# Routing's shares behind the first gather, the second memory's rows scaled ahead of the last outputs

**Profile.** How to read it: one execution, slowest core, us unless ns; L and a number is a source line. 1 busy time by engine, 2 the same in 40 slices (tenths; PEclk the granted TensorE clock), 3 DMA queues, 4 the chain that set the end, 5 groups by cost and what they waited for, 6 DMA issues and landing times.

```text
span 1423.5 us, 16025 instructions
## 1 busy us (share of the span) xinstructions
PE 1257.0 (88%) x6660; PEld 677.1 (48%) x6660; DVE 389.8 (27%) x979; ACT 227.1 (16%) x467; POOL 66.0 (5%) x119
## 2 busy tenths in 40 slices
PE   6999999999999999989999998565699999966656
PEld 5886654445444444445565554121246666422212
DVE  1792311211211121131562232010036334210002
ACT  3022200110011001121261120000014313000001
POOL 0000000000000000000321100000013201000000
PEclk9999899999999999999999999878899999987788
DMA  8954679999999999998503279999996044899996
GB/s 269 389 213 145 236 298 416 422 422 420 422 422 420 421 422 420 422 397 333 178 24 119 89 288 422 422 421 421 420 392 251 31 148 170 344 422 421 421 422 267
DMA packets 89350, 462.63 MB, mean 325 GB/s; under 512 B 13578, under 2 KB 15804, under 8 KB 39612
## 3 DMA queue, kind: packets, MB, share of 16 engines
q1 hardware_dynamic: 88988, 460.52, 80.7%
q10 hardware_dynamic: 288, 1.05, 0.2%
HBM read 460.49 MB, written 1.05 MB: 324 GB/s over the span
## 4 chain that ended last, share of the span: by engine, by line
PE 38%; issue 34%; DMA 19%; DVE 4%; SPq 2%; ACT 2%; POOL 1%; POOLq 0%; DVEq 0%
PE psum L625 36%; DMA weight_ring<-w_up 9%; DMA weight_ring<-w_down 6%; SPq L561 2%; DMA weight_ring<-w_gate 2%; DMA moe_spare_slot<-w_down 2%; PE psum L1814 1%; PE psum L705 1%; ACT columns L755 1%; PE psum L735 1%; POOL l_head_stats L2358 1%; ACT normed_rows L2282 0%; DVE r_affinityT L2650 0%; DMA shape_constants<-constants 0%; DVE r_top L2649 0%
## 5 line engine op out<-in xcount | busy, mean ns | idle before, releaser
L625 PE MATMUL psum<-weight_ring,moe_slots 128*64 128x512 f32 (+1 forms) x1664 | 336.3, 654 | 50.9 <-DMA weight_ring<-w_up 33.3
L625 PEld LDWEIGHTS psum<-weight_ring,moe_slots 128*64 128x64 f32 (+1 forms) x1664 | 98.0, 132 | 230.6 <-issue 228.5
L625 PE MATMUL psum<-weight_ring,moe_hiddenT 128*64 128x512 f32 (+1 forms) x744 | 170.5, 646 | 25.9 <-DMA moe_spare_slot<-w_down 19.8
L625 PE MATMUL psum<-weight_ring,columns 128*128 128x512 f32 (+2 forms) x416 | 151.0, 521 | 0.7 <-ACT columns L755 0.7
L625 PE MATMUL psum<-columns,weight_ring 128*128 128x256 f32 x576 | 127.3, 382 | 2.5 <-ACT columns L755 2.5
L625 PEld LDWEIGHTS psum<-columns,weight_ring 128*128 128x128 f32 x576 | 110.3, 192 | 18.0 <-ACT columns L755 2.0
L1516 ACT ACTIVATE slots_out_high<-psum,moe_slot_weight 128x512 fp32r<-128x512 f32 x48 | 32.9, 687 | 524.9 <-PE psum L625 524.9
L1476 DVE TENSOR_TENSOR moe_gated<-moe_gated,psum 128x512 f32<-128x512 f32 x24 | 25.1, 1044 | 318.0 <-PE psum L625 318.0
L625 PEld LDWEIGHTS psum<-weight_ring,columns 128*128 128x128 f32 x416 | 76.2, 193 | 70.1 <-issue 68.0
L625 PEld LDWEIGHTS psum<-weight_ring,moe_hiddenT 128*64 128x64 f32 (+1 forms) x744 | 49.5, 132 | 117.0 <-issue 113.8
L625 PE MATMUL psum<-moe_pick,normed_rows 128*128 128x128 f32 x768 | 95.2, 285 | 4.6 <-DVE moe_pick L1444 4.6
(11 more groups left out here) (274 smaller groups left out, 1232.9 us busy)
## 6 DMA issues: line engine op xcount, KB each, us to landing
weight_ring<-w SPq DMA_DIRECT2D x155, 1024.0 KB, 17.9
weight_ring<-w_up SPq DMA_DIRECT2D x64, 1024.0 KB, 23.8
weight_ring<-w_down SPq DMA_DIRECT2D x42, 1024.0 KB, 26.5
weight_ring<-w_gate SPq DMA_DIRECT2D x40, 1024.0 KB, 26.0
weight_ring<-w_in SPq DMA_DIRECT2D x18, 1024.0 KB, 14.0
moe_spare_slot<-w SPq DMA_DIRECT2D x18, 1024.0 KB, 17.6
moe_spare_slot<-w_down SPq DMA_DIRECT2D x15, 1024.0 KB, 26.7
squares<-w SPq DMA_DIRECT2D x9, 1024.0 KB, 19.5
```

Of the source, the lines that this page charges most:

```text
L625: return c.pe.matmul(o, lhsT, rhs, start=start, stop=stop)
```

**Starting point.**

- time, median of 3 (lowest to highest): 1425.6 us (1423.77 to 1426.11)
- profiled execution: time / span: 1424.76 / 1423.5 us
- mean granted TensorE clock: 0.944
- TensorE busy: 1257.0 us (88%)
- VectorE busy: 389.8 us (27%)
- ScalarE busy: 227.1 us (16%)
- GpSimd busy: 66.0 us (5%)
- DMA: 462.63 MB, mean 325 GB/s

**Task.**

```python
p_group = softmax(t @ w_route_group + b_route_group)
g_idx = argmax(p_group); p_sel = p_group[g_idx]
le_sel = (t @ w_route_expert + b_route_expert).reshape(-1, 4, 8)[g_idx]
top_v, top_i = top_k(softmax(le_sel), 2)
top_w = top_v / sum(top_v)                       # the two shares
combine = p_sel * one_hot(g_idx * 8 + top_i) @ top_w
for e in range(32):                              # D=1024, FF=512
    out += combine[:, e] * ((silu(t @ w1[e]) * (t @ w3[e])) @ w2[e])
...
x = rmsnorm(x + out)
# second block, layer l: keys and values of the memory
kv = rms_norm(mem, ln_mem_kv[l]) @ w_mem_kv[l]
```

**Modification.** In the routing, VectorE forms the one-hot rows, their sum and the mask of chosen experts directly behind the two indices, then the positions. The shares (exponential's sum, reciprocal, products) and the largest count move to a function that runs behind the first mask of the gather; TensorE waits for the count, set behind the shares, before it first reads them. The useless products fall from 16 to 10. At the end of the first expert stage, ScalarE and VectorE scale the second memory's rows at the start of the last turn, ahead of the last outputs. The scaled rows lie in `squares`, so its slot isn't given back for loads of the last six experts.

```diff
--- before.py
+++ after.py
@@ -251,7 +251,9 @@
             self.held.append(last[slot])
             turns[slot] += 1
             last[slot] = n
-            if now is None or slot != OUT_SLOT[now]:
+
+            late = now == 0 and slot == SQUARES and name[2] >= E1 - 6
+            if now is None or slot != OUT_SLOT[now] and not late:
                 free.append((n, slot))
 
     def first(self, *name):
@@ -1173,7 +1175,7 @@
     r = c.r1
     c.pe.wait_ge(*c.small_loaded)
     tensor_route(c, 4, ("ffn", 0), 0, GROUPS + E1).then_inc(c.logits, 1)
-    tensor_warm(c, 0, 16)
+    tensor_warm(c, 0, 10)
     tensor_positions(c, 0, E1, r.chosen)
     mm(c, c.psum[:, 6, 0:E1], c.ones, r.chosen[:, 0, :], True, False)
     mm(c, c.psum[:, 6, 0:E1], c.ones, r.chosen[:, 1, :], False, True).then_inc(c.most_sum, 1)
@@ -1241,26 +1243,44 @@
     settle(vec.tensor_copy(r.idxf[:, :, 1, :], r.idx[:, :, 1, :]))
     vec.tensor_tensor(r.ex[:, :, :], r.top[:, :, 1, 0:2], r.top[:, :, 1, 0:1].to_broadcast([P, TT, 2]),
                       ALU.subtract).then_inc(c.expert_shift, 1)
+    for t in range(TT):
+        for j in range(2):
+            last = vec.tensor_scalar(r.one_hot[:, t, j, :], c.iota[:, 0:8], r.idxf[:, t, 1, j:j + 1], None, ALU.is_equal)
+    settle(last)
+    settle(vec.tensor_tensor(r.les[:, :, :], r.one_hot[:, :, 0, :], r.one_hot[:, :, 1, :], ALU.add))
+    for t in range(TT):
+        last = in_groups(r, t, r.chosen, r.les[:, t, :], vec)
+    last.then_inc(*c.chosen_in.next(0))
+    vector_positions(c, 0, E1, r.chosen, r.off, r.pos)
+
+
+def in_groups(r, t, dst, src, vec):
+
+    group = r.gsel[:, t, 0:GROUPS].unsqueeze(2).to_broadcast([P, GROUPS, PER_GROUP])
+    return vec.tensor_tensor(dst[:, t, :].rearrange("p (g e) -> p g e", g=GROUPS),
+                             src.unsqueeze(1).to_broadcast([P, GROUPS, PER_GROUP]), group, ALU.mult)
+
+
+def vector_shares(c):
+
+    r, vec = c.r1, c.vec
+
+    def settle(last):
+        last.then_inc(*c.v_own.next())
+        vec.wait_ge(*c.v_own.all())
+
     vec.wait_ge(c.expert_exp, 1)
     settle(vec.tensor_reduce(r.gmax[:, :, 0:1], r.ex[:, :, :], AX.X, ALU.add))
     settle(vec.reciprocal(r.gmax[:, :, 1:2], r.gmax[:, :, 0:1]))
     settle(vec.tensor_tensor(r.gmax[:, :, 2:3], r.gmax[:, :, 1:2], r.gmax[:, :, 3:4], ALU.mult))
     settle(vec.tensor_tensor(r.ex[:, :, :], r.ex[:, :, :], r.gmax[:, :, 2:3].to_broadcast([P, TT, 2]), ALU.mult))
-    for t in range(TT):
-        for j in range(2):
-            last = vec.tensor_scalar(r.one_hot[:, t, j, :], c.iota[:, 0:8], r.idxf[:, t, 1, j:j + 1], None, ALU.is_equal)
-    settle(last)
     settle(vec.tensor_tensor(r.c8[:, :, :, :], r.one_hot[:, :, :, :],
                              r.ex[:, :, :].unsqueeze(3).to_broadcast([P, TT, 2, 8]), ALU.mult))
-    vec.tensor_tensor(r.c8[:, :, 0, :], r.c8[:, :, 0, :], r.c8[:, :, 1, :], ALU.add)
-    settle(vec.tensor_tensor(r.one_hot[:, :, 0, :], r.one_hot[:, :, 0, :], r.one_hot[:, :, 1, :], ALU.add))
-    for t in range(TT):
-        group = r.gsel[:, t, 0:GROUPS].unsqueeze(2).to_broadcast([P, GROUPS, PER_GROUP])
-        for dst, src in ((r.wts, r.c8), (r.chosen, r.one_hot)):
-            last = vec.tensor_tensor(dst[:, t, :].rearrange("p (g e) -> p g e", g=GROUPS),
-                                     src[:, t, 0, :].unsqueeze(1).to_broadcast([P, GROUPS, PER_GROUP]), group, ALU.mult)
-    last.then_inc(*c.chosen_in.next(0))
-    vector_positions(c, 0, E1, r.chosen, r.off, r.pos)
+    settle(vec.tensor_tensor(r.c8[:, :, 0, :], r.c8[:, :, 0, :], r.c8[:, :, 1, :], ALU.add))
+    for t in range(TT):
+        last = in_groups(r, t, r.wts, r.c8[:, t, 0, :], vec)
+    last.then_inc(*c.v_own.next())
+    vec.wait_ge(*c.v_own.all())
     vec.wait_ge(c.most_sum, 1)
     settle(vec.tensor_reduce(r.most[:, 0:1], c.psum[:, 6, 0:E1], AX.X, ALU.max))
     vec.tensor_copy(c.most_int[:, :], r.most[:, 0:1]).then_inc(c.most_known, 1)
@@ -1421,6 +1441,9 @@
         if q < n:
             tensor_halves(c, s, "up", q, tensor_wide(c, s, UP, q))
             pe.wait_ge(*c.silu.of(m, q))
+            if m == 0 and q == 0:
+
+                pe.wait_ge(c.most_known, 1)
             tensor_pick(c, s, q)
         if s.ahead == 1 and q + 1 < n:
             tensor_gather(c, s, q + 1)
@@ -1458,9 +1481,14 @@
 def vector_experts(c, s):
     vec, m, n = c.vec, s.m, s.n
     vector_build_pick(c, s, 0)
+    if m == 0:
+        vector_shares(c)
     vector_gain(c, s, 0)
     vector_build_pick(c, s, 1)
     for q in range(n + 2):
+        if m == 0 and q == n + 1:
+            vec.wait_ge(*squares_free(c))
+            vector_scale(c, ("memory", 2), memory_rows(c, 2), c.normed_memory)
         if q >= 2:
             for half in range(2):
                 cs = slice(half * 512, (half + 1) * 512)
@@ -1489,8 +1517,6 @@
             vector_gain(c, s, q + 1)
         if q + 2 < n:
             vector_build_pick(c, s, q + 2)
-    if m == 0:
-        vector_scale(c, ("memory", 2), memory_rows(c, 2), c.normed_memory)
     for half in range(2):
         vec.wait_ge(*c.scattered.of(m, n - 1, half))
         cs = slice(half * 512, (half + 1) * 512)
@@ -1503,6 +1529,9 @@
 def scalar_experts(c, s):
     act, m, n = c.act, s.m, s.n
     for q in range(n + 2):
+        if m == 0 and q == n + 1:
+            act.wait_ge(*squares_free(c))
+            scalar_scale(c, ("memory", 2), memory_rows(c, 2), c.normed_memory)
         if q >= 2:
             act.wait_ge(*c.first_half.of(m, q - 2))
             act.wait_ge(*c.pick_kept.of(m, q - 2))
@@ -1526,8 +1555,12 @@
             act.activation(s.gated[:, :].rearrange("p (j n) -> p n j", j=KF),
                            c.psum[:, GATE, :].rearrange("p (n j) -> p n j", j=KF),
                            ACT.Silu).then_inc(*c.silu.next(m, q))
-    if m == 0:
-        scalar_scale(c, ("memory", 2), memory_rows(c, 2), c.normed_memory)
+
+
+def squares_free(c):
+
+    last = max(n for n in range(c.weights.first("memory", 2)) if c.weights.slot[n] == SQUARES)
+    return c.used, c.weights.used_after[last]
 
 
 def memory_rows(c, l):
```

**Outcome.** Run time went down by 0.53%.

| | before | after |
|---|---|---|
| time, median of 4 (lowest to highest) | 1425.09 us (1423.77 to 1426.11) | 1416.57 us (1415.29 to 1416.82) |
| profiled execution: time / span | 1424.76 / 1423.5 us | 1416.82 / 1415.5 us |
| mean granted TensorE clock | 0.944 | 0.949 |

The ratio is 0.9947, with a 95% interval of 0.9935 to 0.9959: the kernel became faster, by about 7.5 us. The same two kernels in 11 and 22 executions on another occasion gave 1418.44 against 1423.4 us, ratio 0.9964 (0.9952 to 0.9975), about 5.1 us. Both belong to the result; the part on the reasons says what lies between them.

A forecast was written before the change was run, and what follows sets the result against it. The prediction took TensorE to set the time in the first expert stage, with idle stretches before the first gather and behind the last scatter. 3.0 + 3.2 = 6.2 us gave 1419.4 us, range 1415.8 to 1423.2.

The forecast's parts named there:

- second term: End of the first expert stage: scaling the memory's rows earlier removes TensorE's wait before turning the memory, net 3.2 us.
- routing's term: Routing ahead of the first gather: positions come about 2.5 us earlier and the count's 0.55 us goes, 3.0 us.
- the 0.8 us given back: Last expert outputs: scaling from 618.0 to 622.5 holds ScalarE's output copies, due at 620.7, losing about 0.8 us.
- whatever the branch and the issue gap keep: Behind the last scatter: the branch and the issue gap may keep some more of the gain; no size given.
- a better clock: Hand-over behind the last scatter: better clock may return some of what is lost; no size given.
- first term: Routing ahead of the first gather: shorter VectorE chain and ten warming products start the gather 3.0 us earlier.
- the 3.2 us of the hand-over: Between the last scatter and the memory's keys: TensorE's wait for ScalarE's scaled rows removed, net 3.2 us.

**Why the prediction was right on the sum and wrong on its second term.**

**The main cause of the gain is the routing.** It alone took 1418.39 us beside 1422.94 us, ratio 0.9972 (0.9960 to 0.9983), about 4.0 us; the whole change, timed again in many executions, gave ratio 0.9964 (0.9952 to 0.9975), about 5.1 us. The scaling alone gave 0.9997 (0.9988 to 1.0006). The intervals of the routing alone and of the whole change overlap, so no run shows that the scaling adds to it.

**The routing's term was sized right.** Its 3.0 us lie in the interval of the routing alone, 2.4 to 5.7 us. The forecast had the gather start 3.0 us earlier, by a shorter VectorE chain and six warming products fewer. Measured from the start of the warming run, the gather begins 12.37 us (before) or 11.91 us (old routing, another execution) behind it, and 9.04 to 9.06 us behind it in every execution of the new routing with ten warming products: 2.9 to 3.3 us gained. The two executions of the old routing do not differ in VectorE's steps but in how long the warming run took, 10.05 or 9.59 us. The forecast that the warming run was as much in the way as VectorE's chain held: with the steps moved but sixteen products kept, the gather began 11.09 us behind, 0.5 us of it by the moved steps and the rest by a faster warming run (9.31 us), and the kernel took 1422.15 us beside 1422.94, ratio 0.9993 (0.9983 to 1.0004), no clear gain; removing six products opened 2.0 us more. Six products fewer with the old VectorE chain was not run; in the trace before, the mask was done at 173.18 and TensorE's count of positions began at 174.46, so that alone could have gained at most about 1.3 us. With ten products VectorE's chain sets the pace: the count began 7.0 us behind the start of the warming run whether that run took 4.56 or 6.98 us. The moved shares and count hid under the gather, done at 175.06 in the profile, ahead of the first slots at 175.43.

**That it carries to the end was right too.** The shift of 5.20 us at the first gate product is 5.20 us at the last down product 436 us later, since TensorE waits for no load in that stage (its only wait between them is one of 0.4 us for VectorE).

**The step that failed is the 3.2 us for the wait ahead of turning the memory.** The prediction took ScalarE's scaling to be what holds the memory's keys, so that the wait of 3.20 us for the scaled rows would be saved whole. It also set the 0.8 us given back, and whatever the branch and the issue gap keep, off against a better clock, with no row for that. In the changed kernel the wait turned into an idle stretch of 3.80 us, in which TensorE waits for nothing that the profile shows:

```profile
PE psum L627 <- issue: 3.8, 1, 3.8
PE psum L627 <- DVE slots_out_low L1496: 1.6, 1, 1.6
```

These are TensorE's waits of 600 to 640 us in the kernel after. What fixes its end is seen from TensorE's own branch on the largest expert count. That branch in the view of its line (1582 before, 1615 after; duration in ns, then its start in us):

```profile
L1582 PEldq COMPARE_BRANCH  x1: 353/353/353, 627.5 to 627.5; - x1
```

```profile
L1615 PEldq COMPARE_BRANCH  x1: 445/445/445, 623.0 to 623.0; - x1
```

From the branch to the first work past the stretch it was 6.3 us before (633.83), 6.5 us in the changed kernel (629.46) and again in its repetition, 6.4 us with the scaling alone, and 6.2 us with the new routing and sixteen products. So the old wait of 3.20 us lay inside a longer stretch behind the branch and did not set its end; taking the wait away only moved turning products ahead of that end. With the routing alone no such stretch shows: the turning, held by the old wait, ran until 7.4 us behind the branch, past the point where the stretch ends elsewhere.

With the overflow path's branch and code left out the stretch vanished, the keys started 12.53 us behind the last down product instead of 16.40, and the kernel took 1412.68 us, ratio 0.9929 (0.9909 to 0.9950). ScalarE issues the load of the final norm's gain, 5.0 us long in the trace, ahead of the columns that the keys need; with that issue moved behind them, the columns were ready 1.78 us sooner and the keys did not move (gap 3.75 us, ratio 0.9964). So the gap belongs to TensorE's own instruction stream behind the branch. The Trainium skill, page "Runtime: NRT & Kernel Launch", section "Instruction fetch mechanics", says that a branch taken to a target outside the instructions held near the engine must wait for a fetch of the target. The vanishing of the gap with the branch agrees, its place does not: four, five or sixteen turning products from behind the branch run before TensorE stands. No run separates a fetch from other costs of the branch, so what TensorE waits for stays open.

**What was left of the second term went into slower keys.** From the last down product to the first key product: 17.97 us before, 17.98 with the routing alone, 16.40 to 16.47 with the whole change. From the same point to the first value product: 32.70 before, 31.90 with the routing alone, 32.00 and 32.08 with the whole change, 33.97 with the scaling alone. Against the kernel before, 0.6 to 0.7 us are left at the values; against the routing alone, nothing. With the routing alone the low clock (granted 0.50, the level of 1.2 GHz) fell on the sixteen turning products, which took 3.60 us, and the 64 key instructions took 14.08 us; with the whole change, in both profiled executions, the turning took 1.91 us and the keys 15.77. The low clock costs 1.69 us in either place; it moved from the turning, ahead of the keys, onto the keys. Without the branch, neither was slow (1.91 and 14.08 us). The slow products came behind an idle stretch in every kernel with the branch, but not always behind the longest: with the scaling alone the clock had fallen already behind a wait of 2.30 us, and TensorE stood its 3.82 us later.

**The 0.8 us given back were right.** The forecast was that the scaling, held up by the load of the memory, would in turn hold ScalarE's last output copies. The memory landed at 615.9, 26.9 us behind its issue at 589.0 (26.8 forecast), and the scaling ran until 620.4. The output copy, due at 618.5 (623.68 - 5.20), began at 620.29, 1.8 us late; the last scatter came 0.97 us later than the shift alone would have it.

**Why the first comparison showed 7.5 us** (1425.09 against 1416.57 us, ratio 0.9947). The profiled pair differs by 8.0 us of span, and 3.3 of them do not come from moved work. The gather took 5.44 us before and 3.81 after, 1.63 us. But with the old routing code and the scaling alone it took 3.81 us behind the same idle stretch of 1.28 us, and with the new code 5.44 in one execution and 5.29 in another. So neither the code nor that idle stretch decides the clock there. A side effect of the change is not excluded: in those two slow executions with ten warming products TensorE had also waited 1.03 and 2.43 us for the mask, ahead of the count of positions, and at most 0.24 us in the three fast ones; but the kernel before was slow with no such wait. What decides stays open. The rest lies in the routing of the last layer, 550 us past the changed code. Its routing products and what stands around them, kernel before and kernel after:

```profile
1198.56 4.56 PE L625 MATMUL psum<-route_weights,columns 128*128 128x16 f32 x32 [0.26 <-ACT columns L755]
...
1206.09 4.62 PE L625 MATMUL psum<-shape_constants 128*128 128x256 f32 x16
...
```

```profile
1192.13 3.74 PE L627 MATMUL psum<-route_weights,columns 128*128 128x16 f32 x32 [0.26 <-ACT columns L757]
...
1198.02 4.63 PE L627 MATMUL psum<-shape_constants 128*128 128x256 f32 x16
...
```

The distance between the two starts is 7.53 us before and 5.89 after, 1.64 us for the same instructions (5.72 to 6.19 us in six other profiled executions, one of them with the old routing code), and the granted clock falls to 0.63 and 0.69 in two stretches of 5 us there before, to 0.86 and 0.79 after. The Trainium skill, page "TensorE: Matmul & The Clock Gate", section "What's actually happening", says that the clock gate knows only half and full rate. This case agrees: in the changed kernel the stretches of 2 us read 0.50 from 164 to 168 us and 1.00 from 170 us on, and a value between only where the clock changes, 0.69. Whether the whole of the difference between ratio 0.9947 (4 executions of each) and 0.9964 (11 and 22) is this scatter stays open; the two intervals overlap.

So the time came out inside the range by a right first term, a second term that was almost nothing, and clock levels that happened to help in the first comparison. The second term's luck was the width of the range: it reached from 2.4 to 9.8 us of gain and held the routing alone too. Taken by the repeated ratio, 5.1 us stand against 6.2 forecast; taken by the parts, 3 us of routing stand and the 3.2 us of the hand-over do not.

**What to carry to other kernels.**

A wait that ends a hand-over is worth its length only if nothing else stands behind it: look for a branch between it and the next work, count from the branch to the first work past any idle stretch that the profile calls issue, and ask what remains if the wait is gone. Filler products that are meant to keep the clock up are themselves on the path once the chain beside them shortens; shorten both together. When a gain of half a per cent is split into parts, compare distances between two instructions of one trace, and set aside those that differ only by the granted clock.

**What the runs showed of the hardware that was not expected.**

- Behind the branch TensorE stood for 3.75 to 3.83 us in four executions, once between the fifth and sixth turning product and three times behind the sixteenth; without the branch the stretch was absent. Where TensorE had first waited 3.2 us for the scaled rows, it was 1.2 us (before), 1.78 us (new routing, sixteen warming products) or absent (routing alone). It ended 6.2 to 6.5 us behind TensorE's branch each time that it showed. Where it falls within the code moved with the code ahead of it: behind four or five turning products with sixteen warming products, behind sixteen with ten.
- ScalarE's issue of one 512 KB load behind the same branch took 5.00 to 5.07 us in all kernels that issue it first behind the branch, 1.05 us when it was placed behind the four activations, and 0.38 us without the branch. In all kernels with the branch it ended 5.4 to 5.5 us behind ScalarE's branch, also where it took 1.05 us.
- The same gather of 32 instructions took 3.81 us or 5.29 to 5.44 us, with old and new code alike, and with both lengths of the idle stretch right ahead of it (1.28 us and 0.74 us). Two executions of one and the same program, with the same 0.74 us, gave 3.81 and 5.44 us.
